# Softmax probabilities divided by their row sums before they are transposed, instead of scaling the weighted output

## The edit

The transposes of a slot's probabilities no longer wait for the exponentials (`exped`) but for a new step of VectorE, `normalize`: the reciprocals of the slot's row sums, then a multiplication of the probabilities in place, one tensor_scalar per query tile. The row sums live in the two-buffered `stat` tile beside the row minimum. What turned, stored, reloaded and applied the reciprocals at the level of the head is gone (`invert`, `turn_rec`, `copy_rec`, `load_rec`, `scale`, and the DRAM tensor `recT`). The output tile `mix` has one buffer instead of two, and its store is issued by SyncE instead of ScalarE's queue, at the end of the loads issued during the head after it (for the last two heads after the loop). `bias` no longer waits for `exped`.

```diff
--- before.py
+++ after.py
@@ -1773,13 +1773,11 @@
         negc = pair("negc_bc", [P, T_PROMPT + NS], F32)
         gate = pair("gate", [P, T], F32)
         prob = [sb(f"prob{n}", [P, 1024]) for n in range(4)]
-        stat = pair("stat", [P, 2, 1], F32)
-        sums, rec = pair("sums", [P, TT + 1], F32), pair("rec", [P, TT + 1], F32)
-        rec_rows, rec_bc = sb("rec_rows", [TT + 1, P]), sb("rec_bc", [P, T])
+        stat = pair("stat", [P, 2, 3], F32)
 
         pt_hi = [sb(f"pt_hi{x}", [P, n, w], F32R) for x, n, w in ((0, 4, 512), (1, 8, 512), (2, 5, T_SAMPLE))]
         pt_lo = [sb(f"pt_lo{x}", [P, n, w], F32R) for x, n, w in ((0, 4, 512), (1, 8, 512), (2, 5, T_SAMPLE))]
-        mix = pair("mix", [P, T], F32)
+        mix = sb("mix", [P, T])
         score = [ps(f"score{b}", [P, 1024]) for b in range(2)]
         turned = [ps(f"turned{b}", [P, 512]) for b in range(2)]
         att, prep = ps("att", [P, 512]), ps("prep", [P, 512])
@@ -1792,13 +1790,10 @@
                                            "kc_lo_done", "v_hi_done", "v_lo_done", "vc_hi_done", "vc_lo_done"))
         k_turned, v_turned, kc_turned, k_copied, v_copied = (
             sem(n) for n in ("k_turned", "v_turned", "kc_turned", "k_copied", "v_copied"))
-        k_stored, v_stored = sem("k_stored"), sem("v_stored")
-        mix_stored = [sem(f"mix_stored{b}") for b in range(2)]
-        rec_ready, rec_turned, rec_copied, rec_stored, rec_loaded, scaled = (
-            sem(n) for n in ("rec_ready", "rec_turned", "rec_copied", "rec_stored", "rec_loaded", "scaled"))
+        k_stored, v_stored, mix_stored = sem("k_stored"), sem("v_stored"), sem("mix_stored")
         scored = [sem(f"scored{b}") for b in range(2)]
         biased = [sem(f"biased{b}") for b in range(2)]
-        exped = [sem(f"exped{b}") for b in range(2)]
+        exped, summed, normed = ([sem(f"{n}{b}") for b in range(2)] for n in ("exped", "summed", "normed"))
         p_turned = [sem(f"p_turned{b}") for b in range(2)]
         prob_free = [sem(f"prob_free{b}") for b in range(2)]
         hi_done, lo_done = ([sem(f"pt_{n}_done{b}") for b in range(2)] for n in ("hi", "lo"))
@@ -1842,6 +1837,10 @@
                     .then_inc(stored, 16)
                 sp.dma_start(d[tok + "_sample"][0, 0][:, bass.ds(h, 1)].rearrange("t h c -> t (h c)"),
                              src[0:T_SAMPLE, TT]).then_inc(stored, 16)
+
+            def store_mix(h):
+                sp.wait_ge(gated, h * 3 + 3)
+                sp.dma_start(d["mixT"][bass.ds(h * P, P)], mix[:]).then_inc(mix_stored, 16)
 
             def load(h, b, it, first=False):
 
@@ -1879,6 +1878,8 @@
                 if not first:
                     sp.wait_ge(gated, (h - 1) * 3)
                 sp.dma_start(gate[b][:], zT[bass.ds(h * P + 3 * D_ATT, P)]).then_inc(gate_loaded[b], 16)
+                if not isinstance(h, int) or h > 1:
+                    store_mix(h - 2)
 
             load(0, 0, 0, first=True)
 
@@ -1888,6 +1889,9 @@
             heads(sp, head)
             store_rows("k", k_tok, k_copied, k_stored, HEADS - 1)
             store_rows("v", v_tok, v_copied, v_stored, HEADS - 1)
+            store_mix(HEADS - 2)
+            store_mix(HEADS - 1)
+            sp.wait_ge(mix_stored, 16 * HEADS)
             sp.wait_ge(k_stored, 32 * HEADS)
             sp.wait_ge(v_stored, 32 * HEADS)
 
@@ -1953,8 +1957,6 @@
 
                 if m < 6:
                     src, loaded, done = (k_raw, k_loaded, k_turned) if m < 3 else (v_raw, v_loaded, v_turned)
-                    if m == 3 and (not isinstance(h, int) or h > 1):
-                        pe.wait_ge(rec_copied, h - 1)
                     if m == 0:
                         pe.wait_ge(kc_lo_done, h)
                     elif m <= 3:
@@ -2001,7 +2003,7 @@
 
             def turn_probs(h, s):
                 b = s % 2
-                pe.wait_ge(exped[b], h * 4 + (s // 2 + 1))
+                pe.wait_ge(normed[b], h * 4 + (s // 2 + 1))
                 for n, group in enumerate(GROUPS_OF[s]):
                     gi = first_group[s] + n
                     bank = turned[gi % 2]
@@ -2047,10 +2049,6 @@
                 if half != 0:
                     mm.then_inc(weighed[x], 1)
 
-            def turn_rec(h, hb):
-                pe.wait_ge(rec_ready, h + 1)
-                pe.transpose(prep[0:TT + 1, P:2 * P], rec[hb][:], ident[:]).then_inc(rec_turned, 1)
-
             pe.wait_ge(masks_ready, 1)
             for m in range(7):
                 turn(0, m)
@@ -2065,10 +2063,6 @@
                         scores(h + 1, s % 2, h * 4 + (s // 2 + 1), s - 6, 1 - hb)
                     if s < 7 and not last:
                         turn(h + 1, s)
-                    if s == 2 and not first:
-                        if last:
-                            pe.wait_ge(kc_lo_done, HEADS)
-                        turn_rec(h - 1, 1 - hb)
                     turn_probs(h, s)
                     if s == 0 and not first:
                         weigh(h - 1, 1, 1 - hb, 1)
@@ -2077,9 +2071,6 @@
                     if s == 5:
                         weigh(h, 0, hb)
                     if s == 7:
-                        if last:
-                            pe.wait_ge(rec_copied, HEADS - 1)
-                            turn_rec(h, hb)
                         weigh(h, 1, hb, 0)
             heads(pe, head)
             weigh(HEADS - 1, 1, 1, 1)
@@ -2119,14 +2110,14 @@
                 act.wait_ge(kc_turned, h + 1)
                 nc.scalar.copy(kc_hi[b][:], prep[:]).then_inc(kc_hi_done, 1)
 
-            def exponentials(h, s, hb):
+            def exponentials(h, s):
 
                 b, it = s % 2, h * 4 + s // 2
                 act.wait_ge(biased[b], it + 1)
                 for n, (t, col) in enumerate(SLOTS[s]):
                     width = (t + 1) * P if t < TT else NS
                     e = nc.scalar.activation(prob[s % 4][:, col:col + width], prob[s % 4][:, col:col + width], ACT.Exp,
-                                             scale=-1.0, bias=stat[b][:, n, 0:1], accum_out=sums[hb][:, t:t + 1])
+                                             scale=-1.0, bias=stat[b][:, n, 0:1], accum_out=stat[b][:, n, 1:2])
                 e.then_inc(exped[b], 1)
 
             def high_parts(h, s):
@@ -2146,44 +2137,15 @@
             for m in range(3):
                 copy_v(0, m)
             split_kc(0, 0)
-            exponentials(0, 0, 0)
-
-            def copy_rec(h):
-                act.wait_ge(rec_turned, h + 1)
-                if not isinstance(h, int) or h:
-                    act.wait_ge(rec_stored, h * 16)
-                nc.scalar.copy(rec_rows[:], prep[0:TT + 1, P:2 * P]).then_inc(rec_copied, 1)
-                act.wait_ge(rec_copied, h + 1)
-                act.dma_start(d["recT"][bass.ds(h, 1)].rearrange("a (t c) -> (a t) c", c=P), rec_rows[:]) \
-                    .then_inc(rec_stored, 16)
-
-            def load_rec(h):
-                act.wait_ge(rec_stored, h * 16 + 16)
-                if not isinstance(h, int) or h:
-                    act.wait_ge(scaled, h)
-                row = d["recT"][bass.ds(h, 1)]
-                act.dma_start(rec_bc[:, 0:T_PROMPT], row[:, 0:T_PROMPT].to_broadcast([P, T_PROMPT])) \
-                    .then_inc(rec_loaded, 16)
-                act.dma_start(rec_bc[:, T_PROMPT:], row[:, (TT + 1) * P - T_SAMPLE:].to_broadcast([P, T_SAMPLE])) \
-                    .then_inc(rec_loaded, 16)
-
-            def store_mix(h, hb):
-                act.wait_ge(scaled, h + 1)
-                act.dma_start(d["mixT"][bass.ds(h * P, P)], mix[hb][:]).then_inc(mix_stored[hb], 16)
+            exponentials(0, 0)
 
             def head(h, hb, i, first=False, last=False):
                 for s in range(8):
                     if s < 7:
-                        exponentials(h, s + 1, hb)
+                        exponentials(h, s + 1)
                     elif not last:
-                        exponentials(h + 1, 0, 1 - hb)
+                        exponentials(h + 1, 0)
                     high_parts(h, s)
-                    if s == 2 and not first:
-                        copy_rec(h - 1)
-                    if s == 4 and not first:
-                        load_rec(h - 1)
-                    if s == 7 and not first:
-                        store_mix(h - 1, 1 - hb)
                     if last:
                         continue
                     if s < 2:
@@ -2195,11 +2157,6 @@
                     if s == 6:
                         split_kc(h + 1, 1 - hb)
             heads(act, head)
-            copy_rec(HEADS - 1)
-            load_rec(HEADS - 1)
-            store_mix(HEADS - 1, 1)
-            for b in range(2):
-                act.wait_ge(mix_stored[b], 16 * HEADS // 2)
 
         @block.vector
         def _(dve):
@@ -2212,8 +2169,6 @@
 
                 b, it = s % 2, h * 4 + s // 2
                 dve.wait_ge(scored[b], it + 1)
-                if not isinstance(h, int) or it:
```

(35 more changed lines are left out.)

## What the kernel has to compute

```python
def _fox_block(q, cq, qpos, k, v, ck_t, kpos):
    s = jnp.einsum('bthd,bshd->bhts', q, k, preferred_element_type=jnp.float32) * (HEAD_DIM ** -0.5)
    bias = jnp.transpose(cq.astype(jnp.float32), (0, 2, 1))[..., :, None] - ck_t[:, :, None, :]
    mask = kpos[None, :] <= qpos[:, None]
    s = jnp.where(mask, s + bias, NEG_INF)
    pr = jax.nn.softmax(s, axis=-1)
    return jnp.einsum('bhts,bshd->bthd', pr.astype(v.dtype), v)
```

## The kernel as it stood

| | us |
| --- | --- |
| median of 3 runs | 2417.39 |
| lowest and highest run | 2415.3, 2417.72 |
| time of the profiled execution | 2417.39 |
| its span in the trace | 2415.7 |
| TensorE matmul busy in the span | 2242.0 (93%) |
| VectorE busy | 1539.6 (64%) |
| ScalarE busy | 790.9 (33%) |
| GpSimd busy | 274.2 (11%) |

### Its profile

One profiled execution on the slowest core, in us unless ns is written; L12 is line 12 of the kernel. 1 busy time (PEld: TensorE's weight loads), 2 busy tenths in 40 slices (PEclk: granted clock), 3 DMA queues, 4 the chain that ended last, 5 costly groups with the idle time before them and its releaser, 6 DMA issues. The chain is left out here.

```text
span 2415.7 us, 43198 instructions
## 1 busy us (share of the span) xinstructions
PE 2242.0 (93%) x15969; PEld 2115.7 (88%) x15969; DVE 1539.6 (64%) x2827; ACT 790.9 (33%) x1669; POOL 274.2 (11%) x334
## 2 busy tenths in 40 slices
PE   3999999999899999999689968979999999999996
PEld 3999999999899999999678857967888879999996
DVE  6778776776777888785356646654445656445554
ACT  6542333333533333334366636220001112001112
POOL 0011000000111121111144400000001110001110
PEclk7999999999999999999899989989999999999998
DMA  8484444444767887875276645454445436444442
GB/s 242 149 252 110 142 136 126 146 138 129 272 198 200 224 234 218 238 215 171 94 240 202 210 159 180 126 175 122 113 132 151 121 107 204 111 112 121 110 110 96
DMA packets 401861, 394.65 MB, mean 163 GB/s; under 512 B 75248, under 2 KB 343128, under 8 KB 395248
## 3 DMA queue, kind: packets, MB, share of 16 engines
q1 hardware_dynamic: 353024, 267.17, 38.8%
q0 software_dynamic: 20704, 77.95, 9.7%
q10 hardware_dynamic: 27984, 47.56, 5.9%
HBM read 261.88 MB, written 122.05 MB: 159 GB/s over the span
## 5 line engine op out<-in xcount | busy, mean ns | idle before, releaser
L746 PE MATMUL acc<-t_act,w_hi 128*128 128x264 f32 x5376 | 889.6, 288 | 11.8 <-DVE zb L1307 5.2
L746 PEld LDWEIGHTS acc<-t_act,w_hi 128*128 128x128 f32 x5376 | 750.5, 189 | 18.5 <-issue 17.0
L746 PE MATMUL acc<-t_act,w_lo 128*128 128x264 f32 x2688 | 549.7, 286 | 0.0
L2679 PE MATMUL post_acc<-region_hi,w_post_hi 128*128 128x272 f32 (+1 forms) x1536 | 418.6, 327 | 24.6 <-DVE region_lo L2788 19.8
L746 PEld LDWEIGHTS acc<-t_act,w_lo 128*128 128x128 f32 x2688 | 418.7, 190 | 0.0
L2679 PE MATMUL post_acc<-region_hi,w_post_lo 128*128 128x272 f32 (+1 forms) x1536 | 415.4, 325 | 0.0
L2679 PE MATMUL post_acc<-region_lo,w_post_hi 128*128 128x272 f32 (+1 forms) x1536 | 415.0, 325 | 0.0
L2679 PEld LDWEIGHTS post_acc<-region_hi,w_post_hi 128*128 128x128 f32 x1536 | 258.1, 189 | 51.5 <-issue 16.4
L1300 DVE TENSOR_TENSOR w_lo<-w_raw_f,w_hi 128x512 fp32r<-128x512 f32 x288 | 198.0, 687 | 143.0 <-ACT w_hi L951 142.7
L2679 PEld LDWEIGHTS post_acc<-region_lo,w_post_hi 128*128 128x128 f32 x1536 | 258.6, 189 | 22.0
L2679 PEld LDWEIGHTS post_acc<-region_hi,w_post_lo 128*128 128x128 f32 x1536 | 257.3, 189 | 22.7
(11 more groups left out here) (382 smaller groups left out, 3079.0 us busy)
## 6 DMA issues: line engine op xcount, KB each, us to landing
w_raw_f<-in_w_in_dram SPq DMA_DIRECT2D x96, 512.0 KB, 4.1
w_raw<-in_w_out_dram SPq DMA_DIRECT2D x64, 512.0 KB, 4.8
w_raw<-in_w_pg_dram SPq DMA_DIRECT2D x64, 512.0 KB, 4.8
cT<-zb SPq DMA_DIRECT2D x24, 1056.0 KB, 4.5
zb<-cT POOLq DMA_DIRECT2D x96, 264.0 KB, 6.0
zT<-zb POOLq DMA_DIRECT2D x80, 264.0 KB, 3.6
eT<-e_out ACTq DMA_DIRECT2D x16, 528.0 KB, 3.1
t_act<-tS POOLq DMA_DIRECT2D x7, 1056.0 KB, 10.6
```

Source lines behind the costliest of these rows:

```text
L746: mm = pe.matmul(out[:, c, 0:QN], w[:, k, :], t_act[:, SIDE[r], x, k, c * QN:(c + 1) * QN], start=(opens and k == 0 and m == 0), stop=(k = ...
L2679: mm = pe.matmul(acc[b][:, c, 0:width], w[:, k, :], a[region][:, k, start:start + width], start=(k == 0 and n == 0), stop=(k == KD - 1 and ...
```

## Measured

Slower: a run takes 1.0% more time than it did.

The changed kernel takes 2440.76 us (median of 4 runs, 2435.27 to 2448.24) against 2416.35 us for the kernel before (4 runs): a ratio of 1.0105, 95% interval 1.0076 to 1.0136. It is about 24 us slower. The profiled execution took 2444.54 us.

A forecast was written before the change was run, and what follows sets the result against it. The prediction took TensorE to set the attention stage's pace, with transposes now waiting for VectorE. Late low parts 5, last head 2 and semaphore hops 2, less 2 given back, made 7 us slower: 2424 us, range 2415 to 2440.

The forecast's parts named there:

- TensorE sets the pace of the stage: Attention stage, 1212 to 1423 us: TensorE busy 92% in the 50 us from 1300, VectorE 64%.
- VectorE's average share says nothing: Per head VectorE gains net 4.6 us; 21 to 22 of 26 us stays below TensorE's time, so averages say no change.
- the transposes now wait for VectorE: Each heavy slot of a head takes VectorE 3.1 us against TensorE's 2.5, ahead of the slot's transposes.
- met just in time: TensorE's transposes get their probabilities in time through slack in earlier slots and the 2 us first weighing.
- only one low part late: The low part of slot 6 ends about 0.7 us later, and the weighing behind it already waits on it.
- The multiply costs 0.22 us + 0.52 ns a column, 4.7 us a head: Nine in-place tensor_scalar operations over 5,152 columns per head, 2.7 + 2.0 us, priced from 128x128 and 128x2048 instructions.
- late low parts: Slot 6's low part, 0.7 us late in each of seven heads: 5 us lost.
- the last head: The last head, without turns of the next head, loses about 2 us.
- hops between instructions: Semaphore hops between reciprocal and multiply: 2 us added.
- 2 us are given back: Final 1.26 us scale before the store, and about 0.1 us a head of TensorE for turned reciprocals: 2 us saved.
- The stated rival of 2438 us: Multiply at 1 ns a column, each head losing 2 us more: about 2438 us; no own chance, slower overall 0.60.

## Review

### Why the prediction had the direction right and the size wrong

**The main cause.** The kernel became 24 us slower because the new multiply, a float32 tensor_scalar from SBUF to SBUF, is held up while GpSimd runs its subtractions. The kernel goes through each head in eight steps (slots). In slot 3 the multiply of 640 columns starts beside GpSimd's subtraction for the low part of the next head's queries (q_lo) and takes 2281 ns on average instead of about 550; in slot 7 that of 544 columns meets the one for the values (v_lo) and takes 1327 ns instead of about 510. All 15 multiplies that started with about 1 us or more of a subtraction left ended 0.28 to 0.36 us after it, whenever they had started. TensorE's transposes of the probabilities wait for it, up to 1.8 us at a time, or for the low parts that VectorE subtracts behind it (what the rounded high part of a transposed probability leaves over), up to 1.4 us. With GpSimd's work narrowed to 2 columns the changed kernel took 2413.28 us, ratio 0.9996 (0.9987 to 1.0006), against a ratio of 1.0105 (1.0076 to 1.0136) with it, and the same narrowing left the kernel before where it was, 1.0004 (0.9994 to 1.0014). The meeting of the two engines is therefore worth about 26 us. Taken apart from run to run, the loss of some 25 us is 11.6 us won by what the change takes away, 10.9 us lost by the multiply alone and 26 us lost by its meeting with GpSimd. A second run points the same way with nothing left out: with the multiply in its accumulating form (the same tensor_scalar, which also writes out a sum that nobody reads) a multiply of 640 columns, started 0.02 us into the same subtraction, took 880 ns, and the kernel 2424.68 us, ratio 1.0047 (1.003 to 1.0064), although each such instruction costs more alone.

The Trainium skill, page "SBUF — State Buffer", section "Who interferes with whom", states such a rule: VectorE and GpSimd share a pair of SBUF ports, tensor_scalar can enter a two-port mode that locks it, whichever instruction comes first keeps it to its end, and the form that also writes an accumulator does not take it. The traces agree: the plain multiply ended 0.35 us after GpSimd's instruction, which had come first, and GpSimd's next copy, started while the multiply still ran, took 0.89 us instead of 0.61; the accumulating form was not held up.

**Point by point.**

- *TensorE sets the pace of the stage, so VectorE's average share says nothing; the transposes now wait for VectorE.* Right. TensorE's longest waits, 9.0 and 7.6 us in 173 us, are on the multiply and on the low parts behind it. But the prediction had the transposes themselves met just in time, with only one low part late. That held with GpSimd's work narrowed (0.2 us of waits on the multiply) and not in the changed kernel.
- *The multiply costs 0.22 us + 0.52 ns a column, 4.7 us a head.* Right for an undisturbed VectorE: 754 ns for 1024 columns, 0.55 us for 640. This is the step that failed in the changed kernel: the price came from instructions in stretches of the trace where GpSimd did not contend, and was used where GpSimd is busy for 38% of the time (18.9 of 50 us). Summed over both slots and eight heads, VectorE spent 8 x (2.28 - 0.55) + 8 x (1.33 - 0.51) = 20 us more than priced.
- *The added work costs 5 + 2 + 2 = 9 us by late low parts, the last head and hops between instructions.* Near for what it covers. With GpSimd out of the way the multiply cost 2413.28 - 2402.43 = 10.9 us, and TensorE's waits were chiefly on the low parts; the three terms were not measured one by one.
- *2 us are given back.* Too small by a factor of six. Without the multiply the change took 2402.43 us, 11.6 us under the kernel before. The prediction counted TensorE's transposes of the reciprocals and the last scale, but not ScalarE, which has a third of the span busy and looked irrelevant: it issued the DMAs that stored the reciprocals and loaded them back in the middle of its program, and so was late with copies of keys and values that TensorE waits for. With this round trip left out from the second head on, the kernel before took 2406.99 us, 6.2 us less. The other half was not taken apart.
- *2424 us, 2415 to 2440.* The measured 2440.76 us lies just above the range. That it is so near is luck, as the misses partly cancelled: about 28 us of cost were not counted (26 by the meeting with GpSimd, 2 in the multiply's own price), and about 10 us of gain were not counted either. The stated rival of 2438 us (a multiply at 1 ns a column) is near in number and wrong in kind: with the accumulating form, which did run at about 1.04 ns a column, (1280 - 880) / 384, the kernel took 2424.68 us.

**The clock.** Between 1232 and 1424 us TensorE stood 13 times for 1.2 us or more, waiting for the multiply or for a low part. After ten of these waits its granted clock fell from 1.00 to 0.50, that is from 2.4 to 1.2 GHz, for about 3.4 us; after the other three (1.21, 1.72 and 1.20 us) it did not. The ten stretches cost about 16 us of full clock in 180 us and are most of the 18.3 us by which TensorE's busy time grew. They come with the waits: in the kernel before, without such waits, the clock was 1.00 from 1230 to 1410 us, and with matmuls that nobody reads put into the waits the clock stayed at 1.00, and the kernel took 2432.3 us, ratio 1.0078 (1.0061 to 1.0095). That is 6 to 9 us of the 24, with overlapping intervals, though TensorE had 88 matmuls more to run; perhaps the rest of the slow stretches lay beside VectorE work that TensorE would have waited for anyway, which is an argument and was not tried.

The Trainium skill, page "TensorE: Matmul & The Clock Gate", section "HAM oscillation — how this bites in real kernels", puts the penalty at the time at the lower clock x (1 - 1.2/2.4). By that, 10 x 3.4 us give an estimate of 17 us; the trace agrees on TensorE's busy time (18.3 us more), while the time that the added matmuls won back is about half of it or less.

### What to carry to other kernels

Before putting an SBUF-to-SBUF tensor_scalar of VectorE on the critical path, look in the timeline at what GpSimd does at that place, not only at its busy share; a slower form of the instruction can make the faster kernel (880 instead of about 550 ns alone, and 14 to 16 us less in all). When a change removes work from an engine that is mostly idle, ask what stood behind that work in the same engine's program: here DMA issues of ScalarE delayed copies that the busiest engine waited for. A wait on the busiest engine may be paid twice, once as idle time and once as slow clock behind it: here 18.3 of the 27.2 us by which the span grew were longer busy time of TensorE.

### What the runs showed of the hardware that was not expected

- The same multiply of 640 columns took 0.55 us alone and 2.77 us when it started 0.02 us after a GpSimd subtraction of 2.44 us. The 15 multiplies that met one with about 1 us or more left ended 0.35 to 0.36 us (640 columns), 0.29 to 0.31 us (544) and 0.28 us (512) after it. The loss was mutual at the edge: GpSimd's next cast took 0.89 us, and 0.61 us beside the accumulating form.
- The accumulating form took 0.88 us at 640 columns and 0.78 us at 544 in every head, beside a GpSimd subtraction in seven of them and alone in the last.
- TensorE's clock stayed at 1.00 from 1230 to 1390 us of the kernel with the accumulating form, whose longest wait was 0.9 us, and of the one with GpSimd's work narrowed, whose longest was 1.2 us. In the changed kernel it fell after waits of 1.2 to 1.8 us, though not after all of them: three of 13, one of them 1.72 us long, left it at 1.00.
